# First mixer: the gating of its four output pieces, on VectorE or on GpSimd

### Which function is being tuned?

```python
for l in range(DEPTH):
    mod = cond @ ada_w[l] + ada_b[l]
    shift, scale, gate = jnp.split(mod, 3, axis=-1)
    h = rms_norm(x, norm_g[l]) * (1.0 + scale[:, None, :]) + shift[:, None, :]
    ...
    y = even_mixer(h, even_w_in[j], ...)       # l = 0; ends with mixed @ w_out
    ...
    x = x + gate[:, None, :] * y
```

### What does the change do?

The four gates of the first mixer are no longer in DVE's list. POOL makes them with the function that the second mixer uses: out 0 and out 1 at the head of its rounds 1 and 2, ahead of the small DMA, out 2 in round 3 behind that DMA and ahead of level 0, out 3 behind level 1. ACT waits for POOL's semaphore instead of DVE's. DVE's other instructions keep their order.

```diff
 def scalar_piece(k, n):
     if gated(n):
-        k.nc.scalar.wait_ge(*k.at("gated_even" if PIECES[n][0] == "even" else "pool_w", n))
+        k.nc.scalar.wait_ge(*k.at("pool_w", n))
...
     for i in range(NH):
+        n_out, late = even_pieces(i)[3:]
+        if n_out is not None:
+            gpsimd_gate(k, n_out)
         if i:
             po.wait_ge(*k.at("e_pool", i - 1))
         po.dma_start(k.s_pw, k.a["pool_w"][0][i]).then_inc(*k.up("e_pw", i, 16))
+        if late:
+            gpsimd_gate(k, AT["even", "out", NH - 2])
         for n in range(len(LEVELS)):
             gpsimd_level(k, i, n)
+            if late and n == 1:
+                gpsimd_gate(k, AT["even", "out", NH - 1])
...
             vector_adas(k, i, 0, 3)
-            if n_out is not None:
-                vector_gate(k, n_out)
             vector_even_pooled(k, i - 1)
...
         ve.tensor_scalar(k.s_key[:], f, k.noml[:, i:i + 1], k.oml[:, i:i + 1], MULT, ADD).then_inc(*k.up("e_key", i))
-        if i == 1:
-            vector_gate(k, n_out)
-        elif i:
+        if i > 1:
             vector_even_gb(k, i - 1)
...
-            if late and m in (0, 3):
-                vector_gate(k, AT[S, "out", NH - 2 + m // 3])
```

More of the change, by code:

```diff
@@ L2464, in scalar_spread_half @@
     if c == 0:
-        k.nc.scalar.wait_ge(*k.at("gated_even", AT["even", "out", NH - 1]))
+        k.nc.scalar.wait_ge(*k.at("pool_w", AT["even", "out", NH - 1]))
     k.nc.scalar.activation(k.gate[:, c * T:(c + 1) * T], k.bank[7][:], ACT.Copy).then_inc(*k.up("gate", ("odd", c)))
```

### What did one profiled run look like?

How to read it: one execution, slowest core, us unless ns; L and a number is a source line. 1 busy time by engine, 2 the same in 40 slices (tenths; PEclk the granted TensorE clock), 3 DMA queues, 4 the chain that set the end, 5 groups by cost and what they waited for, 6 DMA issues and landing times.

```text
span 2710.7 us, 38614 instructions
## 1 busy us (share of the span) xinstructions
PE 2652.0 (98%) x15901; PEld 2304.7 (85%) x15901; DVE 1974.0 (73%) x2693; ACT 1081.7 (40%) x1544; POOL 577.1 (21%) x366
## 2 busy tenths in 40 slices
PE   9899999999999999999999999999999999999998
PEld 6677877678899997888999988999988888889997
DVE  7888644656988875458888788888755755788887
ACT  4444555543433425343434334433332332343342
POOL 2211000101444400001544214444000000044440
PEclk9999999999999999999999999999999999999999
DMA  9443222212333332222333323332323223233331
GB/s 301 143 144 122 63 63 63 78 48 78 125 94 103 100 109 73 84 63 69 119 97 122 109 65 122 94 109 94 110 82 109 88 70 100 78 109 94 103 116 47
DMA packets 297890, 268.33 MB, mean 99 GB/s; under 512 B 11047, under 2 KB 265265, under 8 KB 297586
## 3 DMA queue, kind: packets, MB, share of 16 engines
q1 hardware_dynamic: 294050, 256.99, 30.7%
q0 software_dynamic: 2368, 6.64, 0.7%
q10 hardware_dynamic: 1296, 2.23, 0.3%
HBM read 263.72 MB, written 2.10 MB: 98 GB/s over the span
## 4 chain that ended last, share of the span: by engine, by line
PE 76%; DVE 16%; ACT 3%; issue 3%; POOL 1%; DMA 1%; SPq 0%; ACTq 0%; DVEq 0%; POOLq 0%
PE psum L355 13%; PE psum L357 13%; PE psum L356 13%; PE psum L434 6%; PE psum L435 6%; PE psum L436 6%; PE psum L411 2%; PE psum L413 2%; PE psum L412 2%; DVE w_lo L340 2%; DVE acc L530 1%; PE psum L2952 1%; DVE stat L679 1%; DVE w_lo L1043 1%; DVE acc L689 1%
## 5 line engine op out<-in xcount | busy, mean ns | idle before, releaser
L355 PE MATMUL psum<-h_hi,w_hi 128*128 128x256 f32 (+1 forms) x2224 | 720.2, 324 | 15.1 <-DVE consts L1066 4.2
L357 PE MATMUL psum<-h_hi,w_lo 128*128 128x256 f32 (+1 forms) x2224 | 702.1, 316 | 0.0
L356 PE MATMUL psum<-h_lo,w_hi 128*128 128x256 f32 (+1 forms) x2224 | 701.2, 315 | 0.0
L355 PEld LDWEIGHTS psum<-h_hi,w_hi 128*128 128x128 f32 x2224 | 425.6, 191 | 49.9 <-issue 12.0
L356 PEld LDWEIGHTS psum<-h_lo,w_hi 128*128 128x128 f32 x2224 | 425.8, 191 | 28.2 <-issue 4.8
L357 PEld LDWEIGHTS psum<-h_hi,w_lo 128*128 128x128 f32 x2224 | 425.4, 191 | 27.0
L989 POOL TENSOR_TENSOR val<-w_raw 128x512 f32<-128x512 f32 x72 | 100.0, 1389 | 971.9 <-DMA w_raw<-in_ffn_w_in 578.8
L530 DVE SCALAR_TENSOR_TENSOR acc<-psum,acc 128x512 f32<-128x512 f32 x416 | 270.2, 679 | 44.8 <-PE psum L436 44.2
L340 DVE TENSOR_TENSOR w_lo<-w_raw,w_hi 128x2048 fp32r<-128x2048 f32 x98 | 223.4, 2292 | 83.1 <-ACT w_hi L335 76.5
L355 PE MATMUL psum<-t_hiffn,w_hi 128*128 128x256 f32 x864 | 244.9, 283 | 0.4
L356 PE MATMUL psum<-t_loffn,w_hi 128*128 128x256 f32 x864 | 244.5, 283 | 0.0
(11 more groups left out here) (453 smaller groups left out, 5572.7 us busy)
## 6 DMA issues: line engine op xcount, KB each, us to landing
w_raw<-in_ffn_w_in SPq DMA_DIRECT2D x176, 512.0 KB, 5.1
w_raw<-in_ffn_w_out SPq DMA_DIRECT2D x88, 512.0 KB, 6.2
w_raw<-in_ret_w_in SPq DMA_DIRECT2D x48, 512.0 KB, 4.7
ada_raw<-in_ada_w SPq DMA_DIRECT2D x32, 512.0 KB, 4.6
w_raw<-in_odd_w_in SPq DMA_DIRECT2D x32, 512.0 KB, 5.1
w_raw<-in_even_w_in SPq DMA_DIRECT2D x24, 512.0 KB, 6.8
w_raw<-in_gla_w_in SPq DMA_DIRECT2D x24, 512.0 KB, 4.7
ada_first<-in_ada_w SPq DMA_DIRECT2D x32, 256.0 KB, 6.5
```

The source lines that it names most:

```text
L355: k.nc.tensor.matmul(out, ws, xs, start=first, stop=False)
L356: k.nc.tensor.matmul(out, ws, xl, start=False, stop=False)
L357: return k.nc.tensor.matmul(out, wl, xs, start=False, stop=last)
```

### What were the times without the change?

| | us |
|---|---|
| median of three runs (2711.71 to 2712.45) | 2712.3 |
| span of the profiled execution | 2710.7 |
| PE busy | 2652.0 |
| DVE busy | 1974.0 |
| ACT busy | 1081.7 |
| POOL busy | 577.1 |

### Did it help?

New time over old: 1.0039, so close to no change.

The changed kernel takes 2722.0 us (2719.6 to 2723.3) where the kernel before takes 2712.2 on the same chip: ratio 1.0039, 95% interval 1.0026 to 1.0052, so 9.8 us slower. In a later series it was 2719.4 against 2710.8, again 1.0039 [1.0026, 1.0052]. The forecast was 2723.2. The profiled execution spans 2718.0 us; it is the quickest of the first four (2719.56), so it shows 7.3 of the 9.8.

A forecast was written before the change was run, and what follows sets the result against it. The prediction took TensorE (PE), busy for 98% of the span, as the bound. Its terms 0.2 + 0 + 9.2 + 1.5 gave +10.9 us, so a forecast of 2723.2 us, with a range of 2717 to 2728.

The forecast's parts named there:

- out 0: Round 1: POOL's gate makes the pooled chain 2.0 us late, against 2.28 saved on DVE; cost taken as 0.2 us.
- out 1: Round 2: POOL's gate follows the half split and holds L1740 by 1.6 to 1.9 us, under the 2.28 saved; cost 0.
- out 2 holds the scan: Round 3, ahead of level 0: POOL's gate holds DVE's scan L2154 until about 234.8, +4.3 us.
- out 3 holds a split: Round 3, behind level 1: POOL's gate holds DVE's split L546 or L340, +4.5 us.
- levels 2 and 3 in DVE's way: Round 3, behind the last gate: two POOL levels alternate with DVE's splits L546 and L340, +2.2 us.
- PE trailed DVE before: Round 3: PE's first level product stood 0.4 us behind the split of piece ub 3, so it moves less than DVE.
- level loop and clock: Round 3, from the first level product: lighter DVE gives 1.5 us back, PE's clock falling after standing still costs 1.5.
- round 3: PE's first level product moves +10.7 us, 1.5 comes back in the level loop, 1.5 goes to the clock.
- The holding: A GpSimd multiplication stops DVE instructions with two SBUF inputs until it ends, up to 4.6 us each, the scan included.
- The third: Rival: DVE isn't held at the scan of 230.30 or at L546 behind level 1; not slower, 2711.7 us, chance 0.07.
- The second: Rival: only one of the two late gates of round 3 hurts; about +5 us, 2717.3, chance 0.08.
- The first: Rival: round 2's POOL gate gets ahead of DVE's half split and delays PE's value products; +2 to +3, 2725.7, chance 0.13.

The follow-up runs named there:

- out 2 and 3: Kernel before with only the gates of pieces out 2 and out 3 on GpSimd, the other two on VectorE: 2721.5 us, ratio 1.0039.
- out 2 alone: Kernel before with only the gate of piece out 2 on GpSimd, ahead of level 0 of round 3: 2713.1 us, ratio 1.0009.
- the warm one: Changed kernel with unused PE products on constants ahead of round 3's cross products and first level product: 2719.3 us, ratio 1.003 to the kernel before.
- out 3 behind level 4: Changed kernel with the gate of piece out 3 behind level 4 of round 3 instead of level 1: 2716.7 us, ratio 1.0023 to the kernel before.
- out 3 alone: Kernel before with only the gate of piece out 3 on GpSimd, behind level 1 of round 3: 2715.6 us, ratio 1.0019.
- the wait for the half split: Changed kernel with GpSimd waiting for round 2's second half split of piece qf before gating out 1: 2720.3 us, ratio 1.0037 to the kernel before.
- the gates in parts: Changed kernel with the gates of out 2 and out 3 each made by four 128x512 GpSimd instructions: 2718.7 us, ratio 1.0032 to the kernel before.
- out 0 and 1 on GpSimd: Kernel before with only the gates of pieces out 0 and out 1 on GpSimd, the other two on VectorE: 2711.3 us, ratio 1.0005.

### Why the prediction came out right, step by step

The forecast was +10.9 us: the 10.7 of round 3 in this table and 0.2 for out 0.

| step | predicted us | changed kernel | out 2 and 3 |
|---|---|---|---|
| out 0 | +0.2 | none seen | on DVE |
| out 1 | 0 | none seen | on DVE |
| out 2 holds the scan | +4.3 | 5.52 - 1.22 = +4.30 | 5.51 - 1.22 = +4.29 |
| out 3 holds a split | +4.5 | 5.01 - 0.68 = +4.33 | 5.02 - 0.68 = +4.34 |
| levels 2 and 3 in DVE's way | +2.2 | 3.12 - 2.28 = +0.84 | 0.84 + 0.89 = +1.73 |
| PE trailed DVE before | -0.4 | -0.4 | -0.4 |
| level loop and clock | -1.5 + 1.5 = 0 | +0.41 | +0.60 |
| round 3 | +10.7 | +9.49 | +10.58 |

The first level product stands at 249.28 - 211.83 = 37.45 us behind round 2's value products, where it stood at 28.37 before: +9.08, the rows from out 2 to PE's trailing without rounding. From there to the value products it takes 22.43 us instead of 22.02, the +0.41.

**The holding** was right in mechanism, place and size. The open point, whether a scan is held at all, was settled by its 5.52 us in the changed kernel and again in that of out 2 alone; in two of the experiments (the warm one and out 3 behind level 4) the gate came a moment later, the scan went free at 1.23 and 1.22 and the subtraction behind it took 4.92 instead of 0.69. It made no difference which of the two was hit: 4.30 and 4.23 us.

**The levels** were the term that I mis-sized. I took the full duration of both. POOL's level 2 waited 0.78 us for ScalarE, whose factors came late since PE made the cross products at half clock; the second L537 got by, one level cut into L331, and the other fell on L1735, on which PE's next product didn't wait. With out 2 and 3, where PE began the cross products at full clock (0.49 us), both hit (1.73); with out 3 alone, at full clock too, level 2 still waited 0.48 us and only one hit. So 2.2 was more than any of these profiles shows.

**The clock and the loop** nearly cancel as forecast, at larger sizes. In the changed kernel the first level product and the six projections behind it last 4.43 us (249.28 to 253.71), before 2.46 (240.88 to 243.34). The second product of the kernel before, for the 1.29 us above:

```profile
243.34 1.16 PE L2952 MATMUL psum<-e_qs,e_ks 128*128 128x128 f32 x8
```

With 0.13 for it some 2.1 us went to the clock, not 1.5. The loop then gave back 22.02 + 2.1 - 22.43 = 1.7, where I took 1.5; I had 1.2 of it from a row and the rest from "short waits that no row lists", and where the part above 1.2 came from no row shows now either. The wait ahead of the first level product, which I put at about 8 us, was 4.99 (6.51 with out 2 and 3, 7.46 with the wait for the half split). By its own terms the upper bound of this step is 9.8 and not 9.7.

**Luck.** The mechanism and the two large terms were right. That the whole came within 1 to 2 us has some luck in it: the levels were 1.4 too high, and clock and loop together 0.4 too low.

**The rivals.** The third (DVE not held) is excluded by the scan. The second (only one gate hurts) is what each of the two alone does, 2713.1 and 2715.6, and falls as both do. The first (the gate of out 1 wins its race) was seen once, in the profile of the gates in parts, where it cost PE 1.79 us of waiting; how often it comes is not settled. The race is closer than the 0.4 us that I read: the gate was issued 0.19 us behind the start of the half split in the changed kernel and 0.14 in its second profile.

**From round 3 to the time.** Rounds 1 and 2 were 0.7 us shorter in the profiled execution than in that of before, and behind the first mixer 1.5 came back; in the window 2310 to 2340, for one, the granted clock was 1.00 instead of 0.94, in code that the change doesn't touch. 9.49 - 0.7 - 1.5 = 7.3, the difference of the spans. The medians, 9.8 and 8.6 apart, lie around round 3's own 9.5.

### What carries over to other kernels?

Moving work from VectorE to GpSimd doesn't free VectorE while its own instructions are of a kind that is held: a piece that VectorE does in 2.28 us held it for 4.3 us. Held were instructions with two SBUF tensors (splits, the scan, products), and one input is no safeguard: the modulation sum on one tensor took 2.31 us instead of 0.74, while a masked copy from PSUM kept its 0.74. Look for the places where the engine that bounds the kernel has queued work of its own (gates 0 and 1, and out 3 behind level 4, where 3.7 us of holding became 1.6 us of waiting), and keep such instructions out of the short stretches where it waits for a chain on VectorE. If GpSimd's work must be there, fills, which don't read SBUF, cost round 3 only 0.06 us here, though one small instruction was held by them.

### What did the runs show of the hardware?

**The same wait, with and without a fall of the clock.** In round 2, PE is busy 3.54 of 5 us in the kernel before and in that with out 0 and 1 on GpSimd alike, and the clock behind it differs. Windows of the kernel before:

```profile
190.00:195.00 5.00, 3.54 (x23) 2.86 (x22) 3.68 (x5) 3.37 (x7) 2.92 (x3) 1.00 0.23 89
...
200.00:205.00 5.00, 5.00 (x32) 4.39 (x31) 3.94 (x9) 2.67 (x6) 1.30 (x1) 1.00 1.10 308
```

The same windows with out 0 and 1 on GpSimd:

```profile
190.00:195.00 5.00, 3.54 (x20) 2.66 (x18) 3.94 (x4) 2.66 (x7) 3.50 (x3) 1.00 0.08 30
...
200.00:205.00 5.00, 5.00 (x17) 4.23 (x17) 1.49 (x4) 0.80 (x3) 0.67 (x1) 0.50 1.15 307
```

Round 2 is 61.93 us in the first and 65.11 in the second. It isn't the moved gate: with out 2 alone, where rounds 1 and 2 are as in the kernel before, round 2 took 65.03 us, and its window is this:

```profile
200.00:205.00 5.00, 5.00 (x18) 4.32 (x17) 1.76 (x4) 0.89 (x3) 0.00 (x0) 0.55 1.19 303
```

What decides it stays open. A single profiled execution can be off by such 3 us; the change's own cost was only to be had from one round's length and from many executions.

**A multiplication of a tile with itself** took 3.60 us on GpSimd for 128 x 2048, the gate 4.5 to 4.6.

**Filling a part of PE's waits** with products held its clock through them (1.00 in the windows from 238 to 253), and it fell some 1.5 us into the real work that followed, behind the 3.15 us for which PE still stood idle. Whether that idle time is the reason wasn't tested.
